# Token rows of the first three routed tiles found by one-column products, the full routing table built behind the first gathers

**Trace summary.** The page is one execution under the profiler, slowest core; times in us unless marked ns, Lnnn a source line. Parts: engine busy times, 40 slices in busy tenths (PEclk is TensorE's granted clock), DMA queues, the critical chain, the costliest instruction groups (busy, mean ns, idle before and its releaser), DMA issues.

```text
span 791.2 us, 14293 instructions
## 1 busy us (share of the span) xinstructions
PE 764.1 (97%) x5269; PEld 546.8 (69%) x5269; DVE 383.7 (48%) x714; ACT 225.2 (28%) x436; POOL 295.6 (37%) x221
## 2 busy tenths in 40 slices
PE   9999999999999999999999999999999799999992
PEld 7887678776677888777777787888887644333330
DVE  4637766777488689544544112734533722030210
ACT  4131443441423355132414222422201521020100
POOL 0000322254654984354424554534241122332314
PEclk9999999999999999999999999999999999999997
DMA  9352752345655542145544463351670899999943
GB/s 366 114 161 82 212 164 83 106 156 164 176 178 179 176 153 67 58 159 168 175 139 130 144 183 135 100 191 69 239 292 13 324 329 413 374 387 371 383 137 50
DMA packets 72538, 148.32 MB, mean 187 GB/s; under 512 B 13335, under 2 KB 47144, under 8 KB 70420
## 3 DMA queue, kind: packets, MB, share of 16 engines
q1 hardware_dynamic: 65716, 135.43, 49.3%
q0 software_dynamic: 5920, 10.82, 5.5%
q10 hardware_dynamic: 832, 1.16, 0.6%
HBM read 137.71 MB, written 18.90 MB: 198 GB/s over the span
## 4 chain that ended last, share of the span: by engine, by line
PE 88%; DVE 6%; ACT 2%; DMA 1%; issue 1%; POOLq 0%; SPq 0%; POOL 0%; DVEq 0%; ACTq 0%
PE ps L875 22%; PE ps L608 14%; PE ps L1211 10%; PE ps L844 7%; PE ps L1119 6%; PE ps L1281 5%; PE ps L651 3%; PE ps L623 3%; PE ps L901 2%; PE ps L597 2%; PE ps L1200 1%; PE ps L678 1%; PE ps L694 1%; PE ps L707 1%; PE ps L951 1%
## 5 line engine op out<-in xcount | busy, mean ns | idle before, releaser
L608 PE MATMUL ps<-xn,ring 128*128 128x268 f32 (+1 forms) x576 | 137.9, 395 | 0.2 <-ACT qk L1374 0.2
L608 PEld LDWEIGHTS ps<-xn,ring 128*128 128x128 f32 x576 | 108.1, 192 | 25.1 <-issue 4.2
L2574 POOL TENSOR_TENSOR kv<-kv,sgd 128x1024 f32<-128x1024 f32 (+1 forms) x32 | 81.0, 2548 | 101.8 <-DVE tmp L1848 58.0
L1532 ACT ACTIVATE sgt<-sgt,vec 128x260 f32<-128x260 f32 x60 | 30.1, 510 | 122.9 <-DVE sgt L2130 70.8
L2689 POOL DMA_INDIRECT out_y<-cst,gtab x24 | 37.3, 1555 | 70.8 <-DVE cst L2499 42.8
L844 PE MATMUL ps<-br,ring 128*128 128x260 f32 x256 | 60.9, 386 | 0.6 <-DVE sgt L2134 0.6
L875 PE MATMUL ps<-xn,ring 128*128 128x260 f32 x240 | 58.0, 385 | 0.0
L875 PE MATMUL ps<-xn,qb 128*128 128x260 f32 x240 | 57.6, 383 | 0.1
L844 PEld LDWEIGHTS ps<-br,ring 128*128 128x128 f32 x256 | 47.9, 190 | 11.2 <-issue 3.2
L1876 DVE TENSOR_REDUCE sgd<-kv 128x32 f32<-128x1024 f32 (+1 forms) x32 | 40.8, 1280 | 20.4 <-POOL kv L2574 20.4
L875 PEld LDWEIGHTS ps<-xn,qb 128*128 128x128 f32 x240 | 45.4, 190 | 7.4 <-issue 0.4
(11 more groups left out here) (526 smaller groups left out, 1500.9 us busy)
## 6 DMA issues: line engine op xcount, KB each, us to landing
ring<-in_w_mg SPq DMA_DIRECT2D x32, 640.0 KB, 4.8
kv<-in_kc SPq DMA_DIRECT2D x128, 128.0 KB, 2.1
kv<-in_vc SPq DMA_DIRECT2D x128, 128.0 KB, 2.1
ring<-in_w_in SPq DMA_DIRECT2D x24, 512.0 KB, 4.7
kv<-in_w SPq DMA_DIRECT2D x8, 1024.0 KB, 13.4
br<-in_w SPq DMA_DIRECT2D x7, 1024.0 KB
sgd<-in_w SPq DMA_DIRECT2D x6, 1024.0 KB
qk<-in_w SPq DMA_DIRECT2D x6, 1024.0 KB, 12.5
```

Source lines behind the costliest of these rows:

```text
L608: mm = pe.matmul(ps[:, 2 * (t % 2) + h, 0:hw], wsl(c, k), xnv[:, k, col0 + h * hw:col0 + (h + 1) * hw], start=(k == 0), stop=(k == KT - 1))
L1532: act.activation(g, g, ACT.Sigmoid, bias=vv(V_BM + 8 * "ABCD".index(n) + m + i)).then_inc(g_a, 1)
L2574: pool.tensor_tensor(kb, kb, qbc[:, b:b + 1, :].to_broadcast([P, HALF // 2 + (half and u), 256]), ALU.mult)\
```

**Starting point.**

| | us |
|---|---|
| median of three runs | 801.18 |
| lowest, highest | 799.79, 801.73 |
| profiled execution, its own time | 793.12 |
| span of its profile | 791.2 |
| TensorE busy | 764.1 (97%) |
| VectorE busy | 383.7 (48%) |
| ScalarE busy | 225.2 (28%) |
| GpSimd busy | 295.6 (37%) |

**Reference program.**

```python
pg = jax.nn.softmax((t @ rg_w + rg_b), axis=-1)
pg_top, g_idx = lax.top_k(pg, 1)
le_sel = einsum('ng,nge->ne', one_hot(g_idx), (t @ re_w + re_b).reshape(-1, 4, 4))
e_val, e_idx = lax.top_k(le_sel, 2)
wts = jax.nn.softmax(e_val, axis=-1) * pg_top
h = silu(einsum('nd,edf->nef', t, w1)) * einsum('nd,edf->nef', t, w3)
h = h * gate[..., None]            # gate: wts at the two chosen experts, 0 elsewhere
y = hres + einsum('nef,efd->nd', h, w2)
```

**Modification.** Three things are done. First, places are counted from 1 instead of 0, and those within an expert's first 96 rows (`near`) are worked out ahead of the counts; for each of the first three tiles, VectorE compares them with the 128 row numbers (`pick_tile`, 104x640 for each choice), TensorE multiplies each result with the column of token numbers (`near_rows`), and `near_from` writes one column of the gather index. The first three gathers each wait for their own column. Second, the counts of all experts, the far places and the full table come behind that: the marks' product stands within the first tile's expert product (`row_marks`, `row_table`), the weights' behind it (`weight_marks`, `weight_table`), and the tile marks on GpSimd behind the third gather. `rows_T(0)` waits for the third near column. The one-hot buffers move within `ring`, so that the first three transposed tiles don't share their bytes. Third, ScalarE copies all five normalised blocks ahead of the two exponentials, and the residual rows take turns on two pairs of banks.

```diff
         n_t = TILES + OVER
-        oh_row, oh_tile = view(ring, 0, 10, P), view(ring, 10 * P, 2, NB, n_t)
-        steps, marks = view(ring, 10 * (P + n_t), 10, n_t + 1), view(ring, 10 * (P + 2 * n_t + 1), 4, NB, 32)
+        oh_at = ROUNDS * DM
+        oh_row, oh_tile = view(ring, oh_at, 10, P), view(ring, oh_at + 10 * P, 2, NB, n_t)
+        steps, marks = view(ring, oh_at + 10 * (P + n_t), 10, n_t + 1), view(ring, oh_at + 10 * (P + 2 * n_t + 1), 4, NB, 32)
+        pick = [view(ring, at, 2, NB, P) for at in (DM, 2 * ROUNDS * DM, DM)]
+        near, NEAR_BANK = view(ea, 520, ROUNDS, 2, NB), (2, 3, 2)
         from_row, to_row, to_row2 = [gtab[:, i * (n_t + OVER):(i + 1) * (n_t + OVER)] for i in range(3)]
...
+        near_t = (near0, near1, near2)
+        pick_ok = [[(xms, 2 + 2 * t + n) for n in range(2)] for t in range(ROUNDS)]
...
+        def rows_bank(n):
+            return (0, 2, 6)[n % 3] if n < NB else 6 if n % 2 else 0
...
                 if n >= 3:
-                    pe.wait_ge(tt_a, n - 2)
-                bk = (0, 2, 6)[n % 3]
+                    pe.wait_ge(tt_a, n - 2 if n < NB + 2 else n - 1)
+                bk = rows_bank(n)
                 for k in range(KT):
...
             for b in range(NB - 1):
-                pe.matmul(rank[:, b + 1:, :], every[:, 0:RB], selm[:, b:b + 1, :].to_broadcast([RB, NB - 1 - b, NE]),
-                          start=False, stop=(b == NB - 2))
-            pe.matmul(ps[:, 5, 0:NB * NE], every, selm, start=True, stop=True).then_inc(rank_ok[0], 1)
-            for b in range(3):
-                rows_of(hTr, b, NB + b)
...
+                mm = pe.matmul(rank[:, b + 1:, :], every[:, 0:RB], selm[:, b:b + 1, :].to_broadcast([RB, NB - 1 - b, NE]),
+                               start=False, stop=(b == NB - 2))
+            mm.then_inc(rank_ok[0], 1)
+            pe.matmul(ps[:, 5, 0:NB * NE], every, selm, start=True, stop=True).then_inc(cnt_ok[0], 1)
+            def near_rows(t):
+                if t == 0:
+                    pe.wait_ge(tt_a, NB)
+                if t == 2:
+                    pe.wait_ge(tab_ok, 1)
+                for n in range(2):
+                    pe.wait_ge(*pick_ok[t][n])
+                    for b in range(NB):
+                        mm = pe.matmul(ps[:, NEAR_BANK[t], t:t + 1], pick[t][0:RB, 1 - n, b, :], tokid[0:RB, b:b + 1],
+                                       start=(n == 0 and b == 0), stop=(n == 1 and b == NB - 1))
+                mm.then_inc(near_t[t][0], 1)
+            rows_of(hTr, 0, NB)
+            rows_of(hTr, 1, NB + 1)
+            near_rows(0)
+            rows_of(hTr, 2, NB + 2)
+            near_rows(1)
+            near_rows(2)
             rows_of(hTr, 3, NB + 3)
             rows_of(hTr, 4, NB + 4)
...
+            def row_marks():
+                for b in range(NB):
+                    pe.wait_ge(oh_ok, 2 if b < 3 else 3)
...
+                mm.then_inc(tab_t[0], 1)
+            def row_table():
+                pe.wait_ge(sel_ok, 2)
+                pe.matmul(ps[:, 6, 256:256 + n_t], slots[0:64], fold32[0:64, 0:n_t], start=True, stop=True)
+                pe.transpose(ps[:, 6, P:P + 64], slots[0:64], ident[0:64, 0:64]).then_inc(tab_tt[0], 1)
+            def weight_marks():
+                pe.wait_ge(oh_ok, 4)
...
+                mm.then_inc(wts_t[0], 1)
+            def weight_table():
+                pe.wait_ge(sel_ok, 3)
+                pe.matmul(ps[:, 7, P:P + n_t], slots[0:64], fold32[0:64, 0:n_t], start=True, stop=True).then_inc(wts_tt[0], 1)
...
                     if k == 3:
+                        row_marks()
+                    if k == 5:
+                        row_table()
                         rows_T(2)
...
                 mm.then_inc(m_h1, 1)
+                weight_marks()
                 rows_T(4)
...
                         mm.then_inc(m_use, 1)
+                    if k == 3:
+                        weight_table()
...
             pe.wait_ge(tt_a, 2 * NB)
+            pe.wait_ge(tab_ok, ROUNDS)
             rows_T(0)
...
-            def normed(b):
+            act.wait_ge(r1, 1)
+            for b in range(NB):
                 act.wait_ge(tt_t, b + 1)
-                bk = (0, 2, 6)[b % 3]
+                bk = rows_bank(b)
                 act.activation(fold(tk[b], 512), ps[0:RB, bk:bk + 2, :], ACT.Copy, scale=sc[0:RB, 40 + b:41 + b]).then_inc(tt_a, 1)
             act.wait_ge(r1, 2)
             act.activation(rt[0:RB, 0, :, :], rt[0:RB, 0, :, :], ACT.Exp).then_inc(r2, 1)
-            for b in range(2):
-                normed(b)
             act.wait_ge(r1, 3)
             act.activation(rt[0:RB, 16:18, :, 0], rt[0:RB, 1, :, 0].unsqueeze(1).to_broadcast([RB, 2, NB]), ACT.Exp).then_inc(r2, 1)
-            for b in range(2, NB):
-                normed(b)
             for b in range(NB):
                 act.wait_ge(tt_t, NB + b + 1)
-                bk = (0, 2, 6)[(NB + b) % 3]
+                bk = rows_bank(NB + b)
                 act.activation(fold(hres[b], 512), ps[0:RB, bk:bk + 2, :], ACT.Copy).then_inc(tt_a, 1)
...
-            act.wait_ge(g_ok, 1)
             def out_copy(i):
...
                 last = i >= TILES - ROUNDS
+                if i == 0:
+                    act.wait_ge(g_ok, 1)
                 act.wait_ge(m_y, 2 * i + 1)
...
             rank, where = ps[R, 4, 0:NB * NE].rearrange("p (b e) -> p b e", b=NB), fl[2]
-            far_off = fl[3]
+            far_off, inside = fl[3], f2[R].rearrange("p b g e -> p b (g e)")
+            link(ts(where, rank, 32.0, None, ALU.is_ge))
+            link(stt(where, rank, 64.0, where, ALU.is_ge, ALU.add))
+            link(stt(where, where, float(CAP), rank, ALU.mult, ALU.add))
+            tt(where, where, etab[R].unsqueeze(1).to_broadcast([RB, NB, NE]), ALU.add)
+            link(stt(inside, rank, float(CAP), fl[1], ALU.is_lt, ALU.mult))
+            link(tt(inside, inside, where, ALU.mult))
+            link(dve.tensor_reduce(near[R, 0, 1, :], inside, X, ALU.max))
+            def pick_tile(t, n):
+                tt(pick[t][R, n], io_row[R].unsqueeze(1).to_broadcast([RB, NB, P]),
+                   near[R, t, n, :].unsqueeze(2).to_broadcast([RB, NB, P]), ALU.is_equal).then_inc(pick_ok[t][1 - n][0], 1)
+            def near_from(t):
+                dve.wait_ge(*near_t[t])
+                ts(from_row[:, t:t + 1], ps[:, NEAR_BANK[t], t:t + 1], float(FAR), None, ALU.add).then_inc(tab_ok, 1)
+            pick_tile(0, 1)
+            link(dve.tensor_reduce(pos_sum[R, :], inside, X, ALU.add))
+            link(tt(near[R, 0, 0, :], pos_sum[R, :], near[R, 0, 1, :], ALU.subtract))
+            pick_tile(0, 0)
+            for t in range(1, ROUNDS):
+                ins = ts(near[R, t], near[R, 0], float(-P * t), None, ALU.add)
+            link(ins)
+            pick_tile(1, 1)
+            near_from(0)
+            pick_tile(1, 0)
+            pick_tile(2, 1)
+            pick_tile(2, 0)
+            near_from(1)
+            dve.wait_ge(*cnt_ok)
             link(dve.tensor_reduce(ecnt, ps[:, 5, 0:NB * NE].rearrange("p (b e) -> p e b", b=NB), X, ALU.add))
...
             link(stt(far_off, rank, float(CAP), edel[R].unsqueeze(1).to_broadcast([RB, NB, NE]), ALU.is_ge, ALU.mult))
...
             link(stt(row_f[R, :], tile_f[R, :], -float(P), pos_f[R, :], ALU.mult, ALU.add))
+            near_from(2)
             dve.wait_ge(oh2_ok, 1)
...
+            def rows_copy(i):
+                dve.wait_ge(m_t, 2 * i + 2)
+                dve.tensor_copy(xeT[i % (2 * ROUNDS)][:, 4:8, :].rearrange("p k n -> p (k n)"), ps[:, 3 + (2 * i + 1) % 3, :])\
+                  .then_inc(m_td, 1)
             def two_kinds(kind, bk):
...
-            two_kinds(tab_t, 5)
...
+            rows_copy(0)
             dve.wait_ge(r2, 3)
...
             tt(marks[R, 2:4, :, 0:n_t], oh_tile[R], rt[R, 15:17, :, 0:1].to_broadcast([RB, 2, NB, n_t]), ALU.mult).then_inc(oh_ok, 1)
+            two_kinds(tab_t, 6)
+            kinds = [slots[:, 64 + 32 * j:64 + 32 * j + n_t] for j in range(2)]
+            dve.wait_ge(*tab_tt)
+            ts(from_row[:, ROUNDS:n_t], ps[:, 6, 256 + ROUNDS:256 + n_t], float(FAR), None, ALU.add).then_inc(tab_ok, 1)
+            link(dve.tensor_copy(slots[:, 64:128], ps[:, 6, P:P + 64]))
+            rows_copy(1)
+            both = io_row[:, 0:n_t]
+            link(tt(both, kinds[0], kinds[1], ALU.add))
             link(dve.tensor_copy(kinds[0][:, TILES:], both[:, TILES:]))
...
                 link(ts(out[:, 0:n_t], kinds[j], float(FAR), None, ALU.add))
+            two_kinds(wts_t, 7)
+            rows_copy(2)
...
             dve.tensor_copy(itab[:, :], tab_f).then_inc(idx_ok, 1)
-            two_kinds(wts_t, 2)
             dve.wait_ge(*wts_tt)
-            dve.tensor_copy(g_w[:, 0:n_t], ps[:, 2, P:P + n_t]).then_inc(g_ok, 1)
...
             pool.memset(marks[0:RB, :, :, n_t:], 0.0)
-            pool.wait_ge(idx2_ok, 1)
```

(45 more changed lines are left out.)

**Effect.** Change in run time: +1.1%.

The changed kernel took 803.22 us in the median of 22 runs (799.33 to 808.59). The ratio is 1.0106, with a 95% interval of 1.0086 to 1.0125, so the change costs about 8.4 us (794.22 x 0.0106). The profiled execution has a span of 802.8 us at a mean granted clock of 0.975, against 791.2 us and 0.989.

What follows compares the result with a forecast made beforehand. Routing was taken to set the path until the pair product: transposes 3 us earlier, given back by marks, tables and waits, so it starts near 647 against 646.67; with 0.4 us weight table and earlier ranking, net +0.4: 801.6 us, range 799.0 to 804.0.

Steps and rivals of the forecast that it cites:

- TensorE is busy from the pair product of tiles 1 and 2 to the end, so its start moves the end: Routing section sets the path until that product starts, at 646.67 before; what this start moves, the end moves.
- Six compares of 0.78 us on VectorE: Added pick compares of 104x640 on VectorE; with some ten small operations of 0.24 us, 7 us in all.
- Thirty one-column products, at the 0.14 us of a transpose about 4 us, partly in TensorE's idle time: TensorE's added work ahead of the gathered-row transposes: about 4 us, priced by a transpose, partly in idle time.
- The first index near 626, the second 628.6, the third 632.8: When gather index columns are ready; the third waits for counts, far places and steps, another 4 us, and TensorE waits.
- The first transposes 3 us earlier, near 633: Gathered-row transposes on TensorE start near 633 after the third index, against 636.00 before.
- The clock may fall again in the new wait before the transposes: TensorE's granted clock may drop while it waits before the first gathered-row transposes; no size given.
- The clock of 0.72 that the prediction names: TensorE's granted clock before the change, when sixteen transposes took 3.48 us.
- the 2.58 us wait: Time TensorE lost before the change waiting for the one-hot rows; its vanishing is part of the 798.2 us case.
- Mark and table products of 3.4 us inside the first tile: Two mark products and both table products, now inside the first tile, give back 3.4 us of the earlier start.
- Row one-hots near 638 and a wait of 1.3 us at the row table: GpSimd's tile marks follow the third gather, so VectorE has one-hots near 638; TensorE waits about 1.3 us.

Runs made afterwards that it cites:

- one product a tile: Changed kernel with one of ten one-column products of each near tile kept (three, not thirty), first three index columns written as 0 to 127: 796.53 us, ratio 1.0037.

**Why the forecast of no change was wrong.**

The forecast was 801.6 us, 0.4 us above the kernel before; the change cost 1.06%, about 8.4 us. That 803.22 us lies in the range given (799.0 to 804.0) is luck: the kernel before was taken at 801.18 us, its median of three runs, and in 22 runs it is 794.22.

**Main cause.** Thirty matrix products of one column each were put into TensorE's program ahead of the first gathered-row transposes. They ran as 60 passes, each with a weight load of its own, and took 11.6 us; the granted clock fell to 0.50 under them and stayed there for about 20 us. With 128 equal columns in each of the same products, the clock held at 1.00, they took 7.1 us, and the kernel took 796.26 us instead of 803.22. With fp16 operands and one column (30 passes, 1.5 us) it took 795.83 us. Against the kernel before, these are ratios of 1.0033 and 1.0025 instead of 1.0106, so the products account for 0.7 to 0.8 of the 1.06 percentage points.

**The rest**, 0.2 to 0.5%, is mostly the order, as far as the runs show it. In the kernel before, TensorE did two blocks of residual transposes and the weight marks while the first gather was under way. In the change, the marks and tables come after the gather's rows: 0.98 + 0.43 + 1.08 = 2.5 us between the first transposes and the pair product and 0.33 us inside it. In the kernel with fp16 products that stretch took 14.18 us against 10.67 before; 2.5 of the 3.5 us are these, and 0.9 are the first tile's transposes and products at a clock of 0.73 instead of 1.00. With the token marks' product put back ahead of the transposes and GpSimd's tile marks behind the first gather, the stretch took 0.76 us less.

Point by point:

- *TensorE is busy from the pair product of tiles 1 and 2 to the end, so its start moves the end*: right. Counted from the end of the product that folds the logits, which is the common event below too, the pair product started 9.53 us later and the span ended 10.1 us later (186.2 against 176.0).
- *Six compares of 0.78 us on VectorE*: right, about 0.8 us each. VectorE was not what held the chain.
- *Thirty one-column products, at the 0.14 us of a transpose about 4 us, partly in TensorE's idle time*: this is the step that failed. The profile of the kernel before already shows the ten fp32 products of the token table as twenty passes (x20); a transpose is one pass. It should have been 60 passes. At full clock that is 60 x 0.119 = 7.1 us, as measured with 128 columns; at the clock that fell under them it was 11.6 us, nearly all of it on the chain of work that ended last and not in idle time. The Trainium skill's "TensorE: Matmul & The Clock Gate", section "LDWEIGHTS (loading the stationary operand)", has a weight load's time go by the number of its columns and not by the rows that it is contracted over: 128 / 1.2 = 107 ns, so 6.4 us for 60 loads, as an estimate. The trace is a tenth above it: 7.13 us / 60 = 119 ns a pass at full clock.
- *The first index near 626, the second 628.6, the third 632.8*: they came at 628.27, 634.11 and 638.46, or, less the 1.46 us by which the section started later, 0.8, 4.1 and 4.2 us late. The products are the cause: with them in fp16, counted from the common event in the same way, the three came at 625.7, 628.0 and 632.0, each earlier than forecast.
- *The first transposes 3 us earlier, near 633*: they came 5.33 us later, counted from the common event. In every kernel with cheaper products they came 0.2 to 1.4 us earlier than before, never 3.
- *The clock may fall again in the new wait before the transposes*: it fell, but under the first products, in the window from 624 us, and that wait came at 641.69. No price was put on it. The clock of 0.72 that the prediction names was behind the 2.58 us wait; in the window that holds the wait it was 1.00.
- *Mark and table products of 3.4 us inside the first tile*: right in kind; it was 2.5 us ahead of the pair product and 0.33 inside it.
- *Row one-hots near 638 and a wait of 1.3 us at the row table*: VectorE had the one-hots at 642.70, 3.2 us late by the same count, but TensorE was late too, and there was no wait at the table.
- **A term was left out.** The first gather reads rows that must first be written to DRAM, and that write landed 8 to 9 us after the last row was copied. With cheap products the index was ready 3.6 to 5.1 us before the gather could start, which it did at 14.6 to 15.7 us from the common event, against 15.8 before. So finding the index early had at most about a microsecond to win. Queueing three weight loads behind the write, in the kernel with fp16 products, started the gather 3.4 us earlier, and the gather then took 8.27 us instead of 4.82, with the DMA engines busier under it (a share of 1.01 instead of 0.75 in the window from 632 us).

What stays open: no run separates the slow clock in the first tile from the tables. In the window from 636 to 640 us, after the wait for the gather, the clock was 0.83 with one product a tile, 0.59 with 128 columns and 0.73 with fp16 operands. The split of 2.5 and 0.9 us above is of one execution.

**What to carry to other kernels.**

Price a small matrix product by its passes and weight loads, not by its columns, and read the number of passes from rows of the same type in the profile. Look at the granted clock under a run of products with almost no columns: here it fell to 0.50 although the trace shows TensorE busy, and with 128 columns, of no use in themselves, the sixty passes were faster. That helped only while the products held the chain: with thirty fp16 passes, 128 columns also kept the clock up, and the kernel took 796.85 us against 795.83 with one. Before a value is made ready earlier, look for the other things that its reader waits for: here the gather needed a DRAM write that landed later than the new index.

**What the runs showed of the hardware.**

- Under sixty passes of 104x128 weights with one streamed column the granted clock went from 1.00 to 0.50, in a window with TensorE busy for 3.22 of 4.00 us, and it was 0.50 in the next three, busy for 4.00 of 4.00 us; the same sixty with 128 streamed columns left it at 1.00. In fp16, with thirty passes, it was 0.56 with one column and 1.00 with 128 in the window from 624 us. The Trainium skill's "TensorE: Matmul & The Clock Gate", section "HAM oscillation — how this bites in real kernels", looks for pauses of TensorE as what lowers the clock; this trace doesn't bear that out for this fall: the longest pause in the 10 us ahead of it was 0.78 us.
- The time goes with the mean clock. Over the 22 runs of the changed kernel the mean clock was 0.973 in the slowest (808.59 us) and 0.987 in one of the fastest (800.31 us).
- Products of 104x128 weights in fp32 took two passes each, 0.119 us a pass at full clock with 128 columns and 0.208 (8.32 / 40) with one column at a clock of 0.50. In fp16 they took one pass each, about 1.5 us for all thirty with one column.
- The last writes of normalised rows to DRAM (416 KB a block) landed 8 to 9 us after ScalarE had copied them, with expert weights queued ahead; it was 5.6 us with three of those loads behind them. The gather behind it lost what the write had won: 8.27 us instead of 4.82.
